# Transposing queries and keys by DMA instead of on TensorE, with all four programs in a new written order

**Profile.** One profiled execution on the slowest core, in us unless ns is written; L12 is line 12 of the kernel. 1 busy time (PEld: TensorE's weight loads), 2 busy tenths in 40 slices (PEclk: granted clock), 3 DMA queues, 4 the chain that ended last, 5 costly groups with the idle time before them and its releaser, 6 DMA issues.

```text
span 1704.5 us, 30609 instructions; the slowest of 8 cores (1691.5 to 1704.5 us)
## 1 busy us (share of the span) xinstructions
PE 1639.7 (96%) x12138; PEld 827.9 (49%) x12138; DVE 885.5 (52%) x1531; ACT 813.0 (48%) x1402; POOL 70.6 (4%) x70
## 2 busy tenths in 40 slices
PE   5798999999999999879999999999999999999998
PEld 2454555555555555544444444444444444444444
DVE  1368999999979999753332222322323222223212
ACT  2468999999989999763402203122022041120110
POOL 0110011110010000101000000000000000000000
PEclk8898999999999999989999999999999999999999
DMA  9984555564564322799522032031220320311101
GB/s 270 306 199 128 131 150 158 149 153 91 103 127 129 99 91 71 146 176 176 110 74 87 13 117 50 24 125 32 75 87 13 112 56 19 130 31 50 50 1 74
DMA packets 113535, 178.32 MB, mean 105 GB/s; under 512 B 58225, under 2 KB 75249, under 8 KB 113394
## 3 DMA queue, kind: packets, MB, share of 16 engines
q1 hardware_dynamic: 96562, 156.64, 30.8%
q0 software_dynamic: 16832, 19.73, 8.5%
HBM read 149.40 MB, written 33.55 MB: 107 GB/s over the span
## 4 chain that ended last, share of the span: by engine, by line
PE 81%; DVE 8%; DMA 6%; issue 3%; ACT 2%; DVEq 0%; SPq 0%; ACTq 0%
PE p_pss L1185 18%; PE p_po L1213 18%; PE p_pss L1191 18%; PE p_fb L801 9%; PE p_fb L846 5%; PE p_po L923 4%; DMA t_stage<-w_mod 2%; PE p_pss L904 2%; DMA xs_scratch<-t_xres 2%; PE p_pss L753 2%; PE p_pss L896 2%; DVE t_P L1627 1%; DMA t_xres<-x 1%; DVE t_qk_bf L1595 1%; DVE t_xnT L1561 1%
## 5 line engine op out<-in xcount | busy, mean ns | idle before, releaser
L1531 ACT ACTIVATE t_sg<-p_pss 128x512 f32<-128x512 f32 x176 | 105.1, 597 | 696.6 <-PE p_pss L1185 678.7
L1297 ACT ACTIVATE t_P<-p_pss 128x1024 bf16<-128x1024 f32 x378 | 370.4, 1025 | 44.4 <-PE p_pss L904 24.3
L1956 DVE TENSOR_TENSOR t_actT<-p_pss,t_sg 128x512 bf16<-128x512 f32 x176 | 121.7, 692 | 433.5 <-PE p_pss L1191 372.7
L1191 PE MATMUL p_pss<-t_xn2T,t_wu 128*128 128x512 bf16 x1408 | 332.6, 379 | 0.0
L1185 PE MATMUL p_pss<-t_xn2T,t_wg 128*128 128x512 bf16 x1408 | 332.6, 379 | 0.0
L1213 PE MATMUL p_po<-t_wd,t_actT 128*128 128x512 bf16 x1408 | 305.2, 379 | 0.0
L801 PE MATMUL p_fb<-t_w_in_bf,t_xnT 128*128 128x512 bf16 (+1 forms) x1168 | 262.5, 363 | 3.2 <-DVE t_xres L1670 3.2
L1213 PEld LDWEIGHTS p_po<-t_wd,t_actT 128*128 128x128 bf16 x1408 | 137.8, 98 | 166.0
L1191 PEld LDWEIGHTS p_pss<-t_xn2T,t_wu 128*128 128x128 bf16 x1408 | 137.7, 98 | 166.1
L1185 PEld LDWEIGHTS p_pss<-t_xn2T,t_wg 128*128 128x128 bf16 x1408 | 137.4, 98 | 165.1 <-issue 0.6
L1970 DVE TENSOR_TENSOR t_tmp<-p_po,t_g_bc 128x512 f32<-128x512 f32 x64 | 44.3, 692 | 219.0 <-PE p_po L1213 219.0
(11 more groups left out here) (160 smaller groups left out, 1428.5 us busy)
## 6 DMA issues: line engine op xcount, KB each, us to landing
t_stage<-w_mod SPq DMA_DIRECT2D x24, 1024.0 KB, 9.1
t_xt<-x SPq DMA_DIRECT2D x32, 512.0 KB, 5.8
t_xres<-x SPq DMA_DIRECT2D x32, 512.0 KB, 4.0
xs_scratch<-t_xres SPq DMA_DIRECT2D x32, 512.0 KB, 3.3
t_xin<-xs_scratch SPq DMA_DIRECT2D x32, 512.0 KB, 4.4
t_xrs<-xs_scratch SPq DMA_DIRECT2D x32, 512.0 KB, 3.5
out<-t_xrs SPq DMA_DIRECT2D x32, 512.0 KB, 2.6
t_wf<-w_in SPq DMA_DIRECT2D x8, 640.0 KB, 17.3
```

Of the source, the lines that this page charges most:

```text
L1191: mm = e.matmul(pu[J % 2], wu[g][:, k, jj * 128:(jj + 1) * 128], xn2T[blk % 2][:, k, :], start=(k == 0), stop=(k == 7))
L1297: act.on(e.activation(P[:, G % RP, :], pss[G % 2][:], AF.Exp), s_S, G + 1).then_inc(s_P, 1)
L1531: act.on(e.activation(sg[:], pg[J % 2], AF.Silu), s_pg, J + 1).then_inc(s_sg, 1)
L1956: dve.on(e.tensor_tensor(actT[:, j, :], pu[J % 2], sg[:], ALU.mult), s_pu, J + 1).then_inc(s_hid, 1)
```

**Old kernel.**

| what | value |
|---|---|
| time, median of 3 runs | 1705.93 us (1703.7 to 1787.88) |
| profiled execution: its time, its span | 1706.02 us, 1704.5 us |
| spans of the 8 cores | 1691.5 to 1704.5 us, granted clock 0.979 to 0.988 |
| PE busy | 1639.7 us, 96% of the span |
| DVE busy | 885.5 us, 52% |
| ACT busy | 813.0 us, 48% |
| chain that ended last | PE 81%, DVE 8%, DMA 6%, issue 3%, ACT 2% |

**Task.**

```python
h  = _modulate(_rms_norm(x, norm1_g), sh1, sc1)            # x: (4096, 1024) per core
hc = _modulate(_rms_norm(ctx, norm1_g), csh1, csc1)        # ctx: (256, 1024)
q_a, k_a, v_a, q_b, k_b, v_b = _in_proj(h, w_in)           # 512, 128, 128, 512, 512, 512 columns
q_a, k_a = rope(rms(q_a)), rope(rms(k_a))                  # head_dim 64
q_b, k_b = rms(q_b), rms(k_b)
o_a = window attention, |i-j| <= 128, + all context keys, + sink logit      # 8 heads, 2 kv heads
o_b = 2-D neighbourhood attention (8 rows x 16 columns), + bias, + context  # 8 heads
x_new = x + g1 * (concat(rms(o_a), rms(o_b)) @ w_out)
h2 = _modulate(_rms_norm(x_new, norm2_g), sh2, sc2)
out = x_new + g2 * ((silu(h2 @ w_gate) * (h2 @ w_up)) @ w_down)             # hidden 2816
```

**Change tried.** For tiles x >= XD = 9, TensorE's 13 transposes of a tile and VectorE's copy of the queries are gone; SyncE issues two DMA transposes (128x1024 and 128x640, bf16) from `qk_bf` straight into `qT` and `kT`, and VectorE scales the B keys in place. The columns of `raw`, `sq` and `qk_bf` are laid out anew, so that queries and keys are each one stretch, and `kTa`/`kTb` become one `kT`. Small matmuls that rode on the key bank (`late_columns`) get a bank of their own. In the fill, slabs of `w_mod` and `w_out` from the ninth on are loaded behind the row loads of their iteration and used one iteration later. The even, odd and closing iterations of all four programs are written in a new order; output projections are no longer carried into the next iteration. In the closing part GpSimd issues one `w_up` load ahead of three `w_down` loads.

```diff
+XD = 9
-    kTb = sb("keys", "kTb", [128, RK, 4, 128], BF16)
-    kTa = sb("keys", "kTa", [128, RK, 128], BF16)
+    kT = sb("keys", "kT", [128, RK, 5, 128], BF16)
...
+            def transpose_q(x):
+                i = x - 2
+                sp.wait_ge(s_qk, x + 1)
+                sp.wait_ge(s_S, G0[i - RQ + 1])
+                e.dma_start_transpose(out=qT[:, i % RQ], in_=qk_bf[:, 0:1024]).then_inc(d_qT, 16)
+
+            def transpose_k(x):
+                i = x - 2
+                sp.wait_ge(s_qk, x + 1)
+                if i >= RK:
+                    sp.wait_ge(s_S, G0[min(NT, i - RK + 3)])
+                e.dma_start_transpose(out=kT[:, i % RK], in_=qk_bf[:, 1024:1664]).then_inc(d_kT, 16)
...
             def odd(it):                                    # SyncE
+                load_xres(m + 1)
+                if 9 <= it < NX - 1:
+                    transpose_q(x)
+                if it < 29:
+                    load_x(x + 5)
+                if it >= 31:
+                    load_xin(x - NX + 3)
+                if 9 <= it < NX - 1:
+                    transpose_k(x + 1)
+                if it >= 9:
+                    store_x(m + 1)
+                if it < 31:
+                    transpose_xn(x + 3)
+                    load_rope(x + 3)
...
             def head_scale(x):                              # VectorE
-                dve.wait_ge(s_QX, x - 2)
-                dve.wait_ge(s_QY, x)
+                dve.wait_ge(s_QX, min(x, XD) - 2)
+                dve.wait_ge(s_QY, min(x, XD))
+                dve.wait_ge(d_qT, 16 * (x - XD))
+                dve.wait_ge(d_kT, 16 * (x - XD))
...
             def take_keys(x):
+                if x < XD:
...
+                else:
+                    b = kT[:, i % RK, 1:5]
+                    dve.on(e.tensor_scalar(b, b, gBc[:], None, ALU.mult), d_kT, 16 * (x + 1 - XD)).then_inc(s_eQY, 1)
...
             def scores(G):                                  # TensorE
-                pe.wait_ge(s_eQX, n + 1)
+                pe.wait_ge(s_eQX, min(n + 1, XD - 2))
+                pe.wait_ge(d_qT, 16 * (n + 3 - XD))
...
             def odd(it):                                    # TensorE
...
-                query_transposes(x - 1)
+                if it < 11:
+                    query_transposes(x - 1)
...
                 for G in slot(n, "B", "c0"):
                     values(G)
-                key_transposes(x - 1)
...
                 out_projection(m, 0, 0)
                 out_projection(m, 0, 1)
+                for G in slot(n, "B", 3):
+                    scores(G)
                 for G in slot(n, "B", 4):
                     scores(G)
+                for G in slot(n, "B", "c1"):
+                    values(G)
+                out_projection(m, 1, 0)
+                out_projection(m, 1, 1)
                 for G in slot(n, "B", 0):
                     values(G)
-                out_projection(m, 1, 0)
...
             def fill(x):                                    # TensorE
-                for q in {1: (8,), 2: (9,), 3: (10, 11)}.get(x, ()):
+                for q in {2: (8,), 3: (9,), 4: (10, 11)}.get(x, ()):
...
+            pool.wait_ge(s_PV, G0[NT])                      # GpSimd
+            load_wu(4)
             pool.wait_ge(s_S, G0[NT])
             for g in range(3):
                 load_wd(g)
-            pool.wait_ge(s_PV, G0[NT])
-            load_wu(4)
```

More of the change, by code:

```diff
@@ L234, in even @@
         uses.append(("chunk", x, 2))
-        uses.append(("queries", x - 1))
+        if it < 10:
+            uses.append(("queries", x - 1))
         uses.append(("chunk", x, 3))
@@ L588, in sp_program, with fill @@
             e.dma_start(out=esink[:], in_=sink_d.partition_broadcast(128)).then_inc(d_sink, 16)
[L589 to L603, removed]
+            def fill(x):
+                load_x(x + 4)
+                load_rope(x + 2)
+                for q in {0: (8,), 1: (9, 10), 2: (11, 12), 3: (13,), 4: (14,), 5: (15,)}.get(x, ()):
+                    load_slab(q)
+                if x == 2:
                     sp.wait_ge(s_castq[7], 1)
@@ new lines, in even, with odd @@
+                if LAG + 2 <= it < NX - 2:
+                    load_rope(x + 3)
+                if LAG + 2 <= it < 18:
+                    load_slab(it + 11)
+                if it == NX - 2:
+                    transpose_q(x + 1)
+            def odd(it):
+                x, m, n = it, it - LAG - 1, it - LAG
+                load_xres(m + 1)
+                if 9 <= it < NX - 1:
+                    transpose_q(x)
+                if it < 29:
+                    load_x(x + 5)
+                if it >= 31:
+                    load_xin(x - NX + 3)
+                if 9 <= it < NX - 1:
+                    transpose_k(x + 1)
+                if it >= 9:
+                    store_x(m + 1)
+                if it < 31:
+                    transpose_xn(x + 3)
+                    load_rope(x + 3)
+                if it < 17:
+                    load_slab(it + 11)
+                if it == LAG + 1:
+                    store_x(m + 1)
+                if it == NX - 1:
+                    load_xin(x - NX + 4)
@@ new lines, in closing @@
+            def closing(it):
+                x, m, n = it, it - LAG - 1, it - LAG
+                load_xres(m + 1)
+                if it == NX + 2:
+                    load_xin(4)
+                if it < 37:
+                    store_x(m + 1)
+                if it == NX + 2:
+                    load_xin(5)
+            for it in range(LAST):
+                if it < LAG:
+                    fill(it)
+                elif it >= NX:
+                    closing(it)
+                elif it % 2:
+                    odd(it)
+                else:
+                    even(it)
@@ L762, in columns, with late_bank @@
                 return mm
-            def late_columns(bank, q):
+            def late_bank(q):
+                bank, before = banks.take(("late", q), s_mod2, q + 1)
                 pe.wait_ge(s_acc, 16)
@@ L768, in late_columns @@
                     mm = e.matmul(bank[:, 384 + 2 * b:386 + 2 * b], stage[2][:, b * 128:(b + 1) * 128], ones[:, 0:2], start=True, stop=True)
+                    if b == 4 * q:
+                        pe.free(mm, before)
                 mm.then_inc(s_col, 1)
@@ L967, in even @@
                 chunk(x, 2, 0)
+                chunk(x, 2, 1)
+                for G in slot(n, "A", 1):
+                    scores(G)
+                if it < 10:
+                    query_transposes(x - 1)
+                for G in slot(n, "B", "c0"):
+                    scores(G)
+                for G in slot(n, "A", "c0"):
+                    values(G)
+                chunk(x, 3, 0)
+                chunk(x, 3, 1)
+                for G in slot(n, "A", "c1"):
+                    values(G)
@@ new lines, in even @@
+                if it >= LAG + 2:
+                    merge_transposes(m)
+                for G in slot(n, "A", -1):
+                    values(G)
+                for G in slot(n, "A", 0):
+                    values(G)
+                for G in slot(n, "B", "c1"):
+                    scores(G)
+                for G in slot(n, "B", 0):
+                    scores(G)
+                for G in slot(n, "A", 1):
+                    values(G)
+                chunk(x, 4, 0)
+                chunk(x, 4, 1)
@@ new lines, in even @@
+                if 18 <= it < 22:
+                    late_bank(it - 17)
+                for G in slot(n, "B", 1):
+                    scores(G)
+                for G in slot(n, "B", 2):
+                    scores(G)
+                if it == LAG + 2:
+                    key_transposes(x - 1)
+                if it >= LAG + 2:
+                    out_projection(m, 0, 0)
+                for G in slot(n, "B", "c0"):
+                    values(G)
+                if it >= LAG + 2:
+                    out_projection(m, 0, 1)
+                    for G in slot(n, "B", 3):
+                        scores(G)
@@ new lines, in even @@
+                for G in slot(n, "B", 4):
+                    scores(G)
+                if it == LAG:
+                    key_transposes(x - 1)
+                for G in slot(n, "B", "c1"):
+                    values(G)
+                if it >= LAG + 2:
+                    out_projection(m, 1, 0)
+                    out_projection(m, 1, 1)
+                if it == LAG:
+                    for G in slot(n, "B", 3):
+                        scores(G)
+                for G in slot(n, "B", 0):
+                    values(G)
@@ new lines, in even, with odd @@
+                for G in slot(n, "B", 1):
+                    values(G)
+            def odd(it):
+                x, m, n = it, it - LAG - 1, it - LAG
+                for G in slot(n, "A", "c0"):
+                    scores(G)
+                for G in slot(n, "A", "c1"):
+                    scores(G)
+                chunk(x, 0, 0)
+                chunk(x, 0, 1)
```

(106 more changed lines are left out.)

413 lines of the change are left out of this document (156 added, 257 removed).

**Outcome.** The kernel now needs 1.0% less time.

The changed kernel takes 1685.3 us in the median, against 1704.8 us for the kernel before on the same chip; the ratio is 0.9897, with a 95% interval of 0.9879 to 0.9916. The profiled execution took 1683.64 us, its slowest core (core 5) 1682.1 us.

A forecast was written before the change was run, and what follows sets the result against it. The prediction took TensorE to bound the kernel where the change acts: 1706 us less 22.6 for removed transposes, plus 4 for returning waits, less 4 in the closing part, about 1683 us; range 1664 to 1706.

The forecast's parts named there:

- The closing part: After the steady part: output projections no longer carried over fill some of TensorE's holes, a gain of 4 us.
- the fill: Start of the kernel: counted as no gain, since later gate slabs may trade one wait for another.
- the main term: Steady part: 13 transposes leaving TensorE in each of 25 tiles save 22.6 us, 17 as the low bound.
- TensorE bounds the steady part, and removed work comes off the end: From 200 to 700 us TensorE is 97 to 100% busy; removed work shortens the time if VectorE and ScalarE keep pace.
- 4 us of new waits: Steady part: ScalarE gets nothing back and would stand at about 96 of 100, so 4 us of gain return as waits.
- DMA latency and volume don't reach TensorE: Steady part: two transposes a tile, one landing in 3.6 us, queries read iterations later, engines' share 0.26 to 0.55; no cost.
- The strongest way to the other side: SyncE's ordered queue: slow transposes hold the single `qk_bf`, VectorE's head scaling waits 1 to 2 us in 25 iterations; about 1720 us.
- this part stays bound by the loads of the FFN's weights: Closing part: the transition stays bound by weight loads, DMA share 1.10, which counts against the gain there.

**Why the prediction was right in its total, and where its steps were not.**

The forecast was 1683 us, 1664 to 1706, most likely within 2%; the time is 1685.3 us against 1704.8. Total, direction and range are right. The closing part, the fill, and the grounds of the main term were not, and as their errors partly cancel, the near hit of the total is in part luck.

**The main cause.** The gain comes from TensorE's transposes leaving its full stretch, together with SyncE's new queue order. From the first scores to the last scaling of heads, the steady part, the kernel before takes 559.7 us (mean of the cores). With the transposes on DMA in the old queue order it takes 576.9 us, so the transposes alone cost 17.2 us; with the queue reordered as well 549.6 us, a gain of 10.1 us; with the new order of the compute engines on top 543.9 us, 5.7 us more. The new order of everything with the transposes kept on TensorE takes 580.1 us. So neither the transposes nor the new order paid alone, the latter in the one placement of TensorE's transposes that was tried. (The new queue order in the old kernel with nothing else changed was not tried.)

**TensorE bounds the steady part, and removed work comes off the end.** The step holds once the queue is in order. It was sized at 22.6 us for 25 tiles less 4 us of new waits, 18.6 us, and the steady part became 15.8 us shorter: 19.6 us from tile 9 on, where the transposes are gone, less 3.8 us lost ahead of it. The agreement is better than its grounds. Of the 15.8 us only 10.1 came with the transposes and their queue, and 5.7 with the compute order, to which the prediction gave nothing in this stretch. The 4 us of waits were not measured by themselves. ScalarE was forecast at about 96 of 100 in the stretch from 300 to 400 us; it is busy 93 there, and 97 to 99 between 400 and 600 us.

**DMA latency and volume don't reach TensorE.** In the changed order that is so in the steady part: without any DMA transpose it takes 544.6 us, with them 543.9. But the step rested on the landing time and on the share of busy time, and neither is what decides. In the old queue order a query tile's transpose landed in 3.2 us in the median, faster than the 5.7 us in the changed kernel, and yet that order is 26 to 27 us slower. There the transposes held SyncE's queue until the heads were scaled, and the store of the residual rows, whose one buffer the next load needs, went out last, behind the loads. Most of this arose in nine iterations that also load a 1 MB slab of weights: the transposes alone cost 20.5 us in these and gained 2.5 us in the fifteen behind them. In one iteration with a slab the store took 9.1 us to land behind 1.5 MB of loads, where the changed kernel's takes 3.6, and the next residual load and input transpose stood behind it.

**The strongest way to the other side** was that the transposes stand in SyncE's ordered queue, with about 1720 us. The place was right and the way was not: the kernel with the transposes alone takes 1730.1 us, and with the new compute order but the old queue 1721.3 us, but what TensorE waits for there are residual adds (25.6 us directly with the transposes alone), and VectorE for transposed inputs (27.9 us), not a head scaling that was freed late. The changed kernel avoids it by its order: the residual load comes first, the query transpose behind it, and the key transpose, which waits for the scaled heads, directly before the residual store; slabs are issued behind the store, and row loads and input transposes either there or ahead of that wait.

**The closing part** was forecast to gain 4 us and lost 0.8 (77.4 to 78.2 us). The failed step is that the transfers added to it were left out of the sum: with the DMA transposes left out it takes 72.5 us, so the new order would have gained 4.9 us. With the transposes of the last tile the next residual load goes out 12.9 us behind the store of tile 27, in place of 8.6 (mean of the cores), and the part takes 5.7 us longer. With the old orders the part goes from 77.4 to 84.8 us when the transposes are added. Whether that is the shared queue or the shared DMA engines wasn't separated. That this part stays bound by the loads of the FFN's weights did not hold either: with the same loads and the transposes kept on TensorE it takes 70.2 us. A second residual buffer for tiles 29 and 31 changed nothing (78.2 us); the trip of tile 28 stays untested.

**The fill** was counted as zero and is 3.4 us shorter in the profiled runs. The runs with the new fill lie between 132.4 and 135.4 us and those with the old one between 134.3 and 136.5 us, so this difference is hardly clear of the spread. It is lost again by the head scaling of tile 9 (215.6 us from the start before, 216.0 after): between the first scores and that point the new order of the compute engines is 4.5 to 5.3 us slower than the old one, with either queue order. The reason for this was not looked for.

**What to carry to other kernels.**

Before work moves to DMA, draw up the issuing queue of one iteration with its waits: an entry that waits for late data belongs behind everything that could go out earlier, and a short store whose landing releases the next load belongs ahead of bulk loads. Removing work from a full engine and rewriting the order must be judged together: the removal alone was slower (ratio 1.0154), the new order of all engines without it too (1.007, in one placement), and both together faster (0.9897). Look at the iterations with the most bulk traffic by themselves: nine with a 1 MB load held 20.5 us, more than the whole 17.2 us that the steady part lost with the transposes alone. A median time to landing doesn't say whether a transfer is harmless; leaving it out does.

**What the runs showed of the hardware that was not expected.**

The DMA transposes are costly in time of the DMA engines. Against the run without them, the hardware queue moves 10.65 MB more (167.29 against 156.64 MB), and its packets take 34.7 to 36.9% of the span on the eight cores, against 30.0 to 32.0%. In the mean that is 86 us of all 16 engines for 25 tiles (35.8% of 1678.9 us against 30.8% of 1674.5). This makes 124 GB/s for the added bytes, where everything else in that queue ran at 156.64 MB in 516 us, 304 GB/s. Some of the 86 us are other packets that became slower, so the packets' own times are the better measure: those of 256 B, which here are all transposes, moved 141 to 160 GB/s in the changed kernel, and those of 4096 B 318 to 336 GB/s. The number of packets under 512 B grew from 58225 to 101425 (core 5 against core 1). "Advanced Engine Details and Errata" in the Trainium skill, section "X-Bar Transpose (TRN2)", says that transposes by DMA are as fast as regular ones. By the time of their packets these 128x1024 and 128x640 ones are not, and here the measurement decides. Small packets and transposing can't be told apart, as no other transfer here goes in packets of 256 B.

It cost nothing that shows in the steady part, though the engines' share between 300 and 400 us is 0.79 on core 5 with the transposes, and 5.7 us in the closing part. The share doesn't tell the two apart: from 679 to 758.4 us it is 0.92 on core 5 with the transposes and without them.
